# The attention output map as products of rounded parts, with its weights split by GpSimd ahead of three units of the output projection

## The chip, the cores and the metric

The program runs on all 8 cores of one Trainium2 chip, each with a part of the rows. Its time is the device time of the slowest core, in microseconds (us). The engines of a core are TensorE (PE in the profile, PEld its weight loads), VectorE (DVE), ScalarE (ACT), GpSimd (POOL) and SyncE (SP, which issues the loads here).

## The reference

One decoder block for 1024 tokens of width 1024. What matters here is how the two branches meet:

```python
h = rms_norm(x, norm_mix[l])
proj = h @ w_in[l]
q, k, v, qi, ki, wi, u, gates = jnp.split(proj, IN_SPLITS, axis=-1)
...
a = dsa_attention(q, k, v, qi, ki, wi)          # (B, S, 512): top-256 keys of each query
p = multiscale_pool(u, w_pool_group[l], pool_scale[l])
g_attn, g_pool = jnp.split(jax.nn.sigmoid(gates), N_BRANCHES, axis=-1)
merged = g_attn * (a @ w_branch_attn[l]) + g_pool * (p @ w_branch_pool[l])
x = x + merged @ w_out[l]
h2 = rms_norm(x, norm_ffn[l])
x = x + (jax.nn.silu(h2 @ w_ffn_gate[l]) * (h2 @ w_ffn_up[l])) @ w_ffn_down[l]
```

The change is in how `a @ w_branch_attn` is computed (512 inputs, 1024 outputs).

## The kernel before

Each core has 128 rows. The order on each engine is written out by hand; engines meet through semaphores. All large weights come as units of 128 x 2048 fp32 (1 MB) through a ring of 11 slots in SBUF, loaded by SP in a fixed order: SP loads unit n once the count `weights_used`, which PE raises when it has used a unit up, has reached n - 10. The units that matter are ba.0 and ba.1 (the attention map; ba.0 holds input chunks 0 and 1, ba.1 chunks 2 and 3), then wo0.0, wo1.0, wo0.1, wo1.1 (the output projection, `output(j, k)`, j the half of the columns, k the half of the inputs), then those of the feed-forward part.

A product in full precision is done in one of two ways: as one fp32 product, which shows as two matmul records, or as three products of rounded parts (fp32r): high x high, high x low and low x high, one record each. High is the number rounded, low is what is left. For the weights of the feed-forward part ScalarE rounds a unit into one of four tiles `high` and VectorE subtracts (`remainder`, which writes over the unit in its ring slot as `ring_lo`). For the four units of the output projection GpSimd does both (`output_parts(n)`: L483 a cast, L485 a subtraction); their high parts lie in `high[0]`, `wo_hi1`, `high[1]`, `wo_hi3`. The attention map uses the unit as it came, with the fp32 product (`branch`, L788).

Attention runs in eight units u of 4 heads and 32 rows times a number of keys. For each, PE makes the logits, VectorE the row maximum, ScalarE the exponential, PE turns the probabilities (`turn_probs`), multiplies by the values (`values`, L968), VectorE scales (`scaled`, L1270), PE turns the 64-wide heads (`turn_heads`, L974), and VectorE copies them out of PSUM to `attn_t` in two copies (`attn_out`, L1279). `values(u)` waits for `attn_out(u - 2)`, because it writes the same PSUM bank. The map's chunks 0 and 1 (units 0 to 3 fill them) stand among the last units, one chunk and column half at a time; chunks 2 and 3 follow behind the last `attn_out`: four chunk and half pairs in a row.

Behind it VectorE's row is: `remainder(0)` (L1124, ring_lo<-ring,high 128x2048), for each half j the multiply by the gate (L1313, from PSUM), the add of `m_pool` (L1316, both inputs in SBUF), and between and behind them `merged_low` (L1124, from PSUM) and `remainder(1)`. PE turns each half of `merged` (`turn_merged`), ScalarE rounds it, and PE runs `output(0, 0)`, turn of half 1, `output(1, 0)`, `output(0, 1)`, `output(1, 1)` (L1037, L1038, L1041).

Of the kernel before, what the change touches and what calls it, by code (L numbers as in the profile page):

```python
# [7 lines left out]
F32 = mybir.dt.float32  # L8
F32R = mybir.dt.float32r
# [9 lines left out]
P = 128  # L19
# [74 lines left out]
def hybrid_block(nc):  # L94
# [14 lines left out]
    with ExitStack() as ctx:  # L109
# [107 lines left out]
        probs_t = sb("probs_t", [P, HG * 2, NT, P])  # L217
        attn_t = sb("attn_t", [P, KA, P])
        sign_out = probs[:, 1, :]
# [10 lines left out]
        assert place["at"] <= after_h  # L230
        wo_hi = [high[:, 0, :], wo_hi1[:], high[:, 1, :], wo_hi3[:]]

        place["at"] = shared
# [74 lines left out]
        gateh_done, gatel_done = sem("gateh_done"), sem("gatel_done")  # L308
        lastlo_done = sem("lastlo_done")
        lg_done, ri_done, gated_done = sem("lg_done"), sem("ri_done"), sem("gated_done")  # L310
        engines = ctx.enter_context(nc.Block())
# [66 lines left out]
        def _(pool):  # L378
# [101 lines left out]
            def output_parts(n):  # L480
# [4 lines left out]
                pool.tensor_tensor(ring_lo[:, slot, :], ring[:, slot, :], wo_hi[n].bitcast(F32), ALU.subtract).then_inc(wol_done, 1)  # L485

            pool.wait_ge(ql_done, 1)
            used(pool, "gp0.0")
            output_parts(0)
            pool.wait_ge(bias_done, 2)  # L490
            pool.wait_ge(group_done, 1)
            output_parts(1)
            pool.wait_ge(gpool_done, 4)
            for j in range(2):
                cols = slice(j * HALF, (j + 1) * HALF)
                pool.wait_ge(bpool_done, j + 1)
                pool.tensor_tensor(m_pool[:, cols], m_pool[:, cols], g_pool[:, cols], ALU.mult).then_inc(mpool_done, 1)
            output_parts(2)
            used(pool, "ga1.1")
            output_parts(3)  # L500
# [238 lines left out]
        def _(pe):  # L739
# [219 lines left out]
            def values(u):  # L959
# [3 lines left out]
                if u < 2:  # L963
                    pe.wait_ge(bpool_done, u + 1)
                else:
                    pe.wait_ge(attn_done, 2 * (u - 1))
                for c in range(n):
# [7 lines left out]

            def attn_chunk(c):
                return attn_t[:, c, :]

# [20 lines left out]
            for u in range(len(UNITS)):  # L999
                turn_probs(u)  # L1000
                if u + 2 < len(UNITS):
                    products(u + 2)
                    distances(u + 2)
                elif u < last_unit:
                    pe.wait_ge(attn_done, 2 * FIRST_GROUP)
                    branch("ba", OUT_BANKS[0], 0, attn_chunk, slice(0, 1))
                else:
                    branch("ba", OUT_BANKS[0], 0, attn_chunk, slice(1, 2))
                if u >= 1:
                    values(u - 1)  # L1010
                if u >= 2:
                    turn_heads(u - 2)
            branch("ba", OUT_BANKS[1], 1, attn_chunk, slice(0, 1))
            values(last_unit)
            turn_heads(last_unit - 1)
            branch("ba", OUT_BANKS[1], 1, attn_chunk, slice(1, 2))
            turn_heads(last_unit)
            pe.wait_ge(attn_done, 2 * len(UNITS))
            branch("ba", OUT_BANKS[0], 0, attn_chunk, slice(2, 4)).then_inc(ba_first, 1)
            branch("ba", OUT_BANKS[1], 1, attn_chunk, slice(2, 4))  # L1020

# [100 lines left out]
        def _(dve):  # L1122
# [150 lines left out]
            def attn_out(u):  # L1273

                k, g = UNITS[u]
                src = ps[0:HD, 6 + u % 2, P:2 * P].rearrange("p (j o r) -> p o j r", o=2, r=RUN)
                dve.wait_ge(turned_done, u + 1)
                for o in range(2):
                    nc.vector.tensor_copy(attn_t[o * HD:(o + 1) * HD, 2 * g:2 * g + 2, k * RUN:(k + 1) * RUN],  # L1279
                                          src[:, o]).then_inc(attn_done, 1)  # L1280

# [151 lines left out]
```

## Time and profile before

| | us |
|---|---|
| timed runs | 255.1 and 255.67, median 255.38 |
| the profiled execution | 253.89 |
| its span, slowest core (core 2) | 252.1 |
| spans of all cores | 248.8 to 252.1 |
| busy in the span: PE, DVE, ACT, POOL | 237.6, 194.2, 155.3, 80.7 |

The span goes from the first to the last instruction of a core; the profiled execution's own time has 1.8 us around it. Times of instructions are from the span's start. A line number is that of the kernel before.

### The profile page before, as it was taken

To read this page: it belongs to the slowest core of one execution; us is meant where nothing else is said; L and a number is where in the kernel's file an instruction comes from. 1 tells how busy PE (TensorE), PEld (TensorE's weight loads), DVE (VectorE), ACT (ScalarE), POOL (GpSimd) and SP (SyncE) were. 2 spreads that over 40 slices of the span, in tenths; PEclk is the share of its full clock that TensorE was granted. 3 is DMA by queue.
4 is the path that set the end of the run, shared out by engine and by line. 5 is a ranking of instruction groups with operands and counts; after the bars stand their busy time and mean duration, and the time that the engine had idled before them with its cause. 6 is when DMAs were issued, how large, how long until landed. Compare 5 with 4: busy or idle time off the path is not lost.

```text
span 252.1 us, 3408 instructions; the slowest of 8 cores (248.8 to 252.1 us)
## 1 busy us (share of the span) xinstructions
PE 237.6 (94%) x1154; PEld 185.3 (74%) x1154; DVE 194.2 (77%) x321; ACT 155.3 (62%) x264; POOL 80.7 (32%) x75
## 2 busy tenths in 40 slices
PE   6699999999999988978999899999999999999994
PEld 5699999856947443437974587888888888888873
DVE  2568975999888888974635765698898889888972
ACT  2258647656887877546545045887669766966640
POOL 2013245005989889459990000300000000000040
PEclk9589999999999999999999999999999999999999
DMA  5995999999999999993002779999999999991002
GB/s 98 305 259 174 302 303 199 341 344 347 342 333 348 346 334 342 396 337 148 3 0 62 272 204 290 320 346 342 346 342 341 354 330 338 348 357 82 0 0 83
DMA packets 11329, 65.27 MB, mean 259 GB/s; under 512 B 1520, under 2 KB 2544, under 8 KB 4272
## 3 DMA queue, kind: packets, MB, share of 16 engines
q1 hardware_dynamic: 10736, 64.54, 77.3%
q10 hardware_dynamic: 576, 0.52, 0.9%
q8 instruction: 9, 0.15, 0.2%
q14 instruction: 8, 0.07, 0.1%
HBM read 64.53 MB, written 0.52 MB: 258 GB/s over the span
## 4 chain that ended last, share of the span: by engine, by line
PE 67%; DVE 22%; issue 3%; ACT 3%; DMA 3%; SPq 0%; DVEq 0%
DVE reached L1209 10%; PE ps L803 9%; PE ps L1079 8%; PE ps L1084 8%; PE ps L1080 8%; PE ps L1057 4%; PE ps L1058 4%; PE ps L1059 4%; PE ps L742 3%; PE ps L968 3%; PE ps L788 3%; DMA w_key_sb<-w_key 3%; PE ps L777 3%; DVE flip_word L1225 3%; DVE threshold L1227 3%
## 5 line engine op out<-in xcount | busy, mean ns | idle before, releaser
L1124 DVE TENSOR_TENSOR ring_lo<-ring,high 128x2048 fp32r<-128x2048 f32 (+1 forms) x34 | 75.2, 2233 | 12.1 <-ACT high L700 12.1
L700 ACT ACTIVATE high<-ring 128x2048 fp32r<-128x2048 f32 x33 | 62.0, 1909 | 3.1 <-PE ps L1041 3.1
L1079 PE MATMUL ps<-high,h_hi 128*128 128x512 f32 x88 | 35.4, 402 | 0.0
L1080 PE MATMUL ps<-ring_lo,h_hi 128*128 128x512 f32 x88 | 34.3, 390 | 0.0
L507 POOL TENSOR_TENSOR ring_lo<-ring,high 128x1024 fp32r<-128x1024 f32 x1 | 2.9, 2909 | 81.6 <-ACT high L700 81.6
L580 ACT ACTIVATE probs<-scores,threshold 128x464 f32<-128x464 f32 x31 | 21.2, 683 | 12.7 <-DVE threshold L1227 8.7
L803 PE MATMUL ps<-w_key_sb,x_t 128*128 128x192 f32 x128 | 25.3, 357 | 3.3 <-DVE w_key_sb L1139 3.3
L753 PE MATMUL ps<-ring,h_t 128*128 128x512 f32 x64 | 28.1, 592 | 0.0
L1209 DVE TENSOR_SCALAR_CACHE_REDUCE reached<-scores,threshold 128x560 uint8<-128x560 f32 (+1 forms) x32 | 26.0, 811 | 1.2
L803 PEld LDWEIGHTS ps<-w_key_sb,x_t 128*128 128x128 f32 x128 | 23.1, 209 | 4.0 <-issue 3.9
L1084 PE MATMUL ps<-high,h_lo 128*128 128x512 f32 x88 | 23.6, 390 | 0.0
L753 PEld LDWEIGHTS ps<-ring,h_t 128*128 128x128 f32 x64 | 12.0, 190 | 13.6 <-issue 13.4
L1084 PEld LDWEIGHTS ps<-high,h_lo 128*128 128x128 f32 x88 | 16.5, 188 | 3.4
L1079 PEld LDWEIGHTS ps<-high,h_hi 128*128 128x128 f32 x88 | 16.5, 188 | 3.2
L1080 PEld LDWEIGHTS ps<-ring_lo,h_hi 128*128 128x128 f32 x88 | 16.6, 188 | 3.2
L731 ACT ACTIVATE act_hi<-ps 128x256 fp32r<-128x256 f32 x11 | 4.2, 384 | 22.6 <-PE ps L742 22.6
L1057 PE MATMUL ps<-high,act_hi 128*128 128x512 f32 x44 | 17.6, 399 | 0.5 <-DVE act_lo L1124 0.5
L1058 PE MATMUL ps<-ring_lo,act_hi 128*128 128x512 f32 x44 | 17.4, 396 | 0.0
L1059 PE MATMUL ps<-high,act_lo 128*128 128x512 f32 x44 | 17.4, 395 | 0.0
L777 PE MATMUL ps<-h_t,ring 128*128 128x128 f32 (+4 forms) x128 | 16.5, 286 | 0.0
L777 PEld LDWEIGHTS ps<-h_t,ring 128*128 128x128 f32 x128 | 16.3, 191 | 0.3
L1150 DVE TENSOR_REDUCE x_sqr<-x_sq 128x128 f32<-128x1024 f32 x8 | 15.4, 1941 | 1.2 <-ACT x_sq L539 1.2
(193 smaller groups left out, 444.2 us busy)
## 6 DMA issues: line engine op xcount, KB each, us to landing
ring<-w_ring SPq DMA_DIRECT2D x55, 1024.0 KB, 12.1
x_t<-x_tiles SPq DMA_DIRECT2D x7, 512.0 KB, 7.0
x_own<-x_rows SPq DMA_DIRECT2D x2, 512.0 KB, 12.1
w_key_sb<-w_key SPq DMA_DIRECT2D x4, 192.0 KB, 7.4
x_t<-x_tiles ACTq DMA_DIRECT2D x4, 128.0 KB, 6.5
out<-merged SPq DMA_DIRECT2D x2, 256.0 KB, 2.1
m_pool<-x_halo SPq DMA_DIRECT2D x1, 256.0 KB, 13.3
inv_count_sb<-inv_count SPq DMA_DIRECT2D x1, 256.0 KB, 18.1
```

What stands on the lines that cost most here:

```text
L700: act.activation(high[:, (f + 2) % HIGH, :], ring[:, n % RING, :], ACT.Copy).then_inc(hi_done, 1)
L753: last = nc.tensor.matmul(dst, stationary(c), wide(f"{name}.{c // 4}")[:, c % 4, :], start=c == 0, stop=c == n - 1)
L777: last = nc.tensor.matmul(dst, wide(f"{name}.{c // 4}")[:, c % 4, cols], moving(c), start=c == 0, stop=c == KD - 1)
L803: last = nc.tensor.matmul(ps[:, 4 + t % 4, 0:3 * HD], x_t[:, t % 4, c, :], w_key[:, c, :], start=c == 0, stop=c == KD - 1)
L1057: nc.tensor.matmul(dst, s_hi, m_hi, start=first, stop=False)
L1058: nc.tensor.matmul(dst, s_hi, m_lo, start=False, stop=False)
L1059: return nc.tensor.matmul(dst, s_lo, m_hi, start=False, stop=last)
L1079: nc.tensor.matmul(dst, h2_hi[:, 4 * k + c, :], hi[:, c, :], start=k == 0 and c == 0, stop=False)
L1080: nc.tensor.matmul(dst, h2_hi[:, 4 * k + c, :], lo[:, c, :], start=False, stop=False)
L1084: last = nc.tensor.matmul(dst, h2_lo[:, 4 * k + c, :], hi[:, c, :], start=False, stop=k == 1 and c == 3)
L1124: return nc.vector.tensor_tensor(dst, a, b, ALU.subtract)
L1209: nc.vector.tensor_scalar(reached[:, cols], scores[:, cols], value, first, compare, ALU.add, accum_out=into[:]).then_inc(counted, 1)
```

## The change

The attention map becomes three products of rounded parts. The eight fp32 products of PE (four chunks by two column halves) become 24 fp32r products (`out_map`). VectorE writes each attention unit twice: the rounded values to `attn_hi` (the two copies, now with rounding), and two subtractions more, from PSUM and `attn_hi`, to `attn_lo`. What waited for the copies (`values`, the map's chunks) now waits for these subtractions (`attnlo_done`). The units ba.0 and ba.1 are split by GpSimd (`branch_parts(k)`, a cast and a subtraction each), with their high parts in `high[1]` and `wo_hi3`, which are the homes of the third and fourth unit of the output projection. These two are therefore split once PE has used ba.0 and ba.1 up.

```diff
+            def branch_parts(k):
+                slot = AT[f"ba.{k}"] % RING
+                landed(pool, AT[f"ba.{k}"])
+                pool.tensor_copy(ba_hi[k], ring[:, slot, :]).then_inc(bah_done, 1)
+                pool.wait_ge(bah_done, k + 1)
+                pool.tensor_tensor(ring_lo[:, slot, :], ring[:, slot, :], ba_hi[k].bitcast(F32), ALU.subtract).then_inc(bal_done, 1)
...
-            output_parts(1)
+            branch_parts(0)
+            used(pool, "ga1.1")
+            branch_parts(1)
             pool.wait_ge(gpool_done, 4)
...
+            output_parts(1)
+            used(pool, "ba.0")
             output_parts(2)
-            used(pool, "ga1.1")
+            used(pool, "ba.1")
             output_parts(3)
...
-                    pe.wait_ge(attn_done, 2 * (u - 1))
+                    pe.wait_ge(attnlo_done, 2 * (u - 1))
...
-            def attn_chunk(c):
-                return attn_t[:, c, :]
+            def out_map(j, part):
+                cols = slice(j * HALF, (j + 1) * HALF)
+                dst = ps[:, OUT_BANKS[j], :]
+                for c in range(KA)[part]:
+                    k = c // 2
+                    pe.wait_ge(bah_done, k + 1)
+                    pe.wait_ge(bal_done, k + 1)
+                    hi, lo = (chunks(a, 2)[:, c % 2, cols] for a in (ba_hi[k], ring_lo[:, AT[f"ba.{k}"] % RING, :]))
+                    nc.tensor.matmul(dst, attn_hi[:, c, :], hi, start=c == 0, stop=False)
+                    nc.tensor.matmul(dst, attn_hi[:, c, :], lo, start=False, stop=False)
+                    last = nc.tensor.matmul(dst, attn_lo[:, c, :], hi, start=False, stop=c == KA - 1)
+                    if j and c % 2:
+                        last.then_inc(weights_used, 1)
+                return last
...
-            branch("ba", OUT_BANKS[1], 1, attn_chunk, slice(1, 2))
+            out_map(1, slice(1, 2))
             turn_heads(last_unit)
-            pe.wait_ge(attn_done, 2 * len(UNITS))
-            branch("ba", OUT_BANKS[0], 0, attn_chunk, slice(2, 4)).then_inc(ba_first, 1)
-            branch("ba", OUT_BANKS[1], 1, attn_chunk, slice(2, 4))
+            pe.wait_ge(attnlo_done, 2 * len(UNITS))
+            out_map(0, slice(2, 4)).then_inc(ba_first, 1)
+            out_map(1, slice(2, 4))
...
-                    nc.vector.tensor_copy(attn_t[o * HD:(o + 1) * HD, 2 * g:2 * g + 2, k * RUN:(k + 1) * RUN],
-                                          src[:, o]).then_inc(attn_done, 1)
+                    nc.vector.tensor_copy(attn_hi[own[o]], src[:, o]).then_inc(attn_done, 1)
+                for o in range(2):
+                    dve.wait_ge(attn_done, 2 * u + o + 1)
+                    minus(attn_lo[own[o]], src[:, o], attn_hi[own[o]].bitcast(F32)).then_inc(attnlo_done, 1)
```

GpSimd's instructions from the first unit of the output projection to the end, in the kernel before (`wo_hi_128` is `wo_hi1`, `wo_hi_129` is `wo_hi3`; `w_landed7` to `w_landed10` are the ring slots of wo0.0 to wo1.1):

```order
61 L483 CAST high<-ring 128x2048 [waits w_landed7,weights_used,ql_done]
62 L485 TENSOR_TENSOR ring_lo<-ring,high 128x2048 [waits woh_done]
63 L483 CAST wo_hi_128<-ring 128x2048 [waits w_landed8,group_done,bias_done]
64 L485 TENSOR_TENSOR ring_lo<-ring,wo_hi_128 128x2048 [waits woh_done]
65 L497 TENSOR_TENSOR m_pool<-m_pool,g_pool 128x512 [waits bpool_done,gpool_done]
66 L497 TENSOR_TENSOR m_pool<-m_pool,g_pool 128x512 [waits bpool_done]
67 L483 CAST high<-ring 128x2048 [waits w_landed9]
68 L485 TENSOR_TENSOR ring_lo<-ring,high 128x2048 [waits woh_done]
69 L483 CAST wo_hi_129<-ring 128x2048 [waits w_landed10,weights_used]
70 L485 TENSOR_TENSOR ring_lo<-ring,wo_hi_129 128x2048 [waits woh_done]
```

The same place of the kernel after (`w_landed5` and `w_landed6` are the slots of ba.0 and ba.1):

```order
63 L495 CAST high<-ring 128x2048 [waits w_landed5,group_done,bias_done]
64 L497 TENSOR_TENSOR ring_lo<-ring,high 128x2048 [waits bah_done]
65 L495 CAST wo_hi_129<-ring 128x2048 [waits w_landed6,weights_used]
66 L497 TENSOR_TENSOR ring_lo<-ring,wo_hi_129 128x2048 [waits bah_done]
67 L511 TENSOR_TENSOR m_pool<-m_pool,g_pool 128x512 [waits bpool_done,gpool_done]
68 L511 TENSOR_TENSOR m_pool<-m_pool,g_pool 128x512 [waits bpool_done]
69 L488 CAST wo_hi_128<-ring 128x2048 [waits w_landed8]
70 L490 TENSOR_TENSOR ring_lo<-ring,wo_hi_128 128x2048 [waits woh_done]
71 L488 CAST high<-ring 128x2048 [waits w_landed9,weights_used]
72 L490 TENSOR_TENSOR ring_lo<-ring,high 128x2048 [waits woh_done]
73 L488 CAST wo_hi_129<-ring 128x2048 [waits w_landed10,weights_used]
74 L490 TENSOR_TENSOR ring_lo<-ring,wo_hi_129 128x2048 [waits woh_done]
```

The two map units came in behind the first unit of the output projection, the two `m_pool` products stand behind them, and the third and fourth unit of the output projection (rows 71 to 74) wait for `weights_used`, the third with a new wait.

VectorE's instructions from the last scaling of heads to the second add of `m_pool`, before:

```order
192 L1270 TENSOR_SCALAR heads_out<-ps,row_inv 128x64 [waits ri_done,pv_done]
193 L1279 COPY attn_t<-ps 64x2x32 [waits turned_done]
194 L1279 COPY attn_t<-ps 64x2x32
195 L1279 COPY attn_t<-ps 64x2x32 [waits turned_done]
196 L1279 COPY attn_t<-ps 64x2x32
197 L1124 TENSOR_TENSOR ring_lo<-ring,high 128x2048 [waits hi_done]
198 L1313 TENSOR_TENSOR merged<-ps,g_attn 128x512 [waits ba_first,gattn_done]
199 L1316 TENSOR_TENSOR merged<-merged,m_pool 128x512 [waits mpool_done,gated_done]
200 L1124 TENSOR_TENSOR merged_lo<-ps,merged_hi 128x512 [waits mergedt_done]
201 L1313 TENSOR_TENSOR merged<-ps,g_attn 128x512 [waits weights_used]
202 L1316 TENSOR_TENSOR merged<-merged,m_pool 128x512 [waits mpool_done,gated_done]
```

and after:

```order
198 L1298 TENSOR_SCALAR heads_out<-ps,row_inv 128x64 [waits ri_done,pv_done]
199 L1308 CAST attn_hi<-ps 64x2x32 [waits turned_done]
200 L1308 CAST attn_hi<-ps 64x2x32
201 L1152 TENSOR_TENSOR attn_lo<-ps,attn_hi 64x2x32 [waits attn_done] x2
202 L1308 CAST attn_hi<-ps 64x2x32 [waits turned_done]
203 L1308 CAST attn_hi<-ps 64x2x32
204 L1152 TENSOR_TENSOR attn_lo<-ps,attn_hi 64x2x32 [waits attn_done] x2
205 L1152 TENSOR_TENSOR ring_lo<-ring,high 128x2048 [waits hi_done]
206 L1344 TENSOR_TENSOR merged<-ps,g_attn 128x512 [waits ba_first,gattn_done]
207 L1347 TENSOR_TENSOR merged<-merged,m_pool 128x512 [waits mpool_done,gated_done]
```

Two subtractions came in behind each pair of copies; the rest of the row is as it was.

## Rows read from the trace of the kernel before

**Rows 1.** The page, part 4: the chain that ended last, by engine.

```profile
PE 67%; DVE 22%; issue 3%; ACT 3%; DMA 3%; SPq 0%; DVEq 0%
```

**Rows 2.** Windows of core 2: stretch, length, busy us (instructions), PE clock, DMA share, GB/s.

```profile
129.00:141.00 12.00, 11.24 (x51) 6.38 (x50) 6.43 (x17) 4.58 (x4) 2.87 (x1) 1.00 0.27 88
...
154.00:200.00 46.00, 46.00 (x209) 37.46 (x208) 38.28 (x29) 33.10 (x31) 2.00 (x1) 1.00 1.00 336
```

**Rows 3.** Timeline of PE, core 2: start, duration, line, tiles, idle before.

```profile
129.27 1.12 PE L788 MATMUL ps<-ring,attn_t 128*128 128x512 f32 x2 [0.20 <-DVE attn_t L1279]
...
135.98 0.27 PE L974 MATMUL ps<-ident,heads_out 128*64 128x128 f32 x1
...
136.81 3.70 PE L788 MATMUL ps<-ring,attn_t 128*128 128x512 f32 x8 [0.56 <-DVE attn_t L1279]
...
140.46 0.66 PE L742 MATMUL ps<-ident,merged 128*128 128x128 f32 x4
...
141.89 0.47 PE L1037 MATMUL ps<-high,merged_hi 128*128 128x512 f32 x1 [0.78 <-ACT merged_hi L706]
142.20 0.39 PE L1038 MATMUL ps<-ring_lo,merged_hi 128*128 128x512 f32 x1
142.43 0.40 PE L1037 MATMUL ps<-high,merged_hi 128*128 128x512 f32 x1
...
144.74 0.60 PE L742 MATMUL ps<-ident,merged 128*128 128x128 f32 x4
...
150.64 0.40 PE L1037 MATMUL ps<-wo_hi,merged_hi 128*128 128x512 f32 x1
```

**Rows 4.** Timeline of DVE behind the last attention unit, core 2.

```profile
136.29 0.47 DVE L1279 COPY attn_t<-ps 64x64 f32<-64x64 f32 x2 [0.42 <-PE ps L974]
136.78 2.29 DVE L1124 TENSOR_TENSOR ring_lo<-ring,high 128x2048 fp32r<-128x2048 f32 x1
139.00 0.68 DVE L1313 TENSOR_TENSOR merged<-ps,g_attn 128x512 f32<-128x512 f32 x1
139.71 0.69 DVE L1316 TENSOR_TENSOR merged<-merged,m_pool 128x512 f32<-128x512 f32 x1
```

**Rows 5.** Timeline of POOL at the second output unit and m_pool, core 2.

```profile
109.94 1.89 POOL L483 CAST wo_hi<-ring 128x2048 fp32r<-128x2048 f32 x1 [6.49 <-DVE bias L1254]
111.91 4.55 POOL L485 TENSOR_TENSOR ring_lo<-ring,wo_hi 128x2048 fp32r<-128x2048 f32 x1
116.41 2.54 POOL L497 TENSOR_TENSOR m_pool<-m_pool,g_pool 128x512 f32<-128x512 f32 x2
```

**Rows 6.** Groups by form, DVE: count, busy us, mean ns, idle before.

```profile
L1124 DVE TENSOR_TENSOR qi_st<-ps,qi_st 64x128 fp32r<-64x128 f32 x8 | 2.3, 289 | 2.3 <-ACT qi_st L554 2.1
```

**Rows 7.** Timelines of POOL and DVE at 98 to 104 us, core 2.

```profile
98.90 4.55 POOL L485 TENSOR_TENSOR ring_lo<-ring,high 128x2048 fp32r<-128x2048 f32 x1
...
102.44 1.02 DVE L1234 SCALAR_TENSOR_TENSOR kept_from<-above,step 128x1 f32<-128x1 f32 x1
```

**Rows 8.** Timeline of DVE, core 4.

```profile
102.45 0.16 DVE L1234 SCALAR_TENSOR_TENSOR kept_from<-above,step 128x1 f32<-128x1 f32 x1
```

**Rows 9.** Timelines of POOL and DVE in the tail, core 2.

```profile
241.92 0.69 DVE L1124 TENSOR_TENSOR ring_lo<-ring,high 128x512 fp32r<-128x512 f32 x1 [1.08 <-ACT high L700]
...
241.97 2.91 POOL L507 TENSOR_TENSOR ring_lo<-ring,high 128x1024 fp32r<-128x1024 f32 x1 [81.62 <-ACT high L700]
...
242.97 0.48 DVE L1354 SCALAR_TENSOR_TENSOR act_nat<-ps,rs,silu 128x256 f32<-128x256 f32 x1 [0.35 <-ACT silu L724]
243.37 2.05 DVE L1124 TENSOR_TENSOR ring_lo<-ring,high 128x512 fp32r<-128x512 f32 x1
```

**Rows 10.** The page, part 2: DMA busy tenths in 40 slices of the span.

```profile
DMA  5995999999999999993002779999999999991002
```

**Rows 11.** Core 4: a timeline row of PE, and windows with the granted clock.

```profile
100.83 0.79 PE L938 MATMUL ps<-k_hi,q_st 128*128 128x512 f32 x1 [2.71 <-ACT pool_t L625]
...
101.00:104.00 3.00, 3.00 (x6) 0.50 0.97 347
```

More of the change, by code:

```diff
@@ L217, in hybrid_block @@
         probs_t = sb("probs_t", [P, HG * 2, NT, P])
-        attn_t = sb("attn_t", [P, KA, P])
+        attn_hi = sb("attn_hi", [P, KA, P], F32R)
         sign_out = probs[:, 1, :]
@@ L231, in hybrid_block @@
         wo_hi = [high[:, 0, :], wo_hi1[:], high[:, 1, :], wo_hi3[:]]
+        ba_hi = [high[:, 1, :], wo_hi3[:]]
+        place["at"] = match_at
+        attn_lo = sb("attn_lo", [P, KA, P], F32R)
+        assert place["at"] <= after_match
         place["at"] = shared
@@ L309, in hybrid_block @@
         lastlo_done = sem("lastlo_done")
+        bah_done, bal_done, attnlo_done = sem("bah_done"), sem("bal_done"), sem("attnlo_done")
         lg_done, ri_done, gated_done = sem("lg_done"), sem("ri_done"), sem("gated_done")
@@ L1004, in _ @@
                 elif u < last_unit:
-                    pe.wait_ge(attn_done, 2 * FIRST_GROUP)
-                    branch("ba", OUT_BANKS[0], 0, attn_chunk, slice(0, 1))
+                    pe.wait_ge(attnlo_done, 2 * FIRST_GROUP)
+                    out_map(0, slice(0, 1))
                 else:
-                    branch("ba", OUT_BANKS[0], 0, attn_chunk, slice(1, 2))
+                    out_map(0, slice(1, 2))
                 if u >= 1:
@@ L1012, in _ @@
                     turn_heads(u - 2)
-            branch("ba", OUT_BANKS[1], 1, attn_chunk, slice(0, 1))
+            out_map(1, slice(0, 1))
             values(last_unit)
             turn_heads(last_unit - 1)
-            branch("ba", OUT_BANKS[1], 1, attn_chunk, slice(1, 2))
+            out_map(1, slice(1, 2))
             turn_heads(last_unit)
-            pe.wait_ge(attn_done, 2 * len(UNITS))
-            branch("ba", OUT_BANKS[0], 0, attn_chunk, slice(2, 4)).then_inc(ba_first, 1)
-            branch("ba", OUT_BANKS[1], 1, attn_chunk, slice(2, 4))
+            pe.wait_ge(attnlo_done, 2 * len(UNITS))
+            out_map(0, slice(2, 4)).then_inc(ba_first, 1)
+            out_map(1, slice(2, 4))
             def turn_merged(j):
@@ L1277, in attn_out @@
                 dve.wait_ge(turned_done, u + 1)
+                own = [(slice(o * HD, (o + 1) * HD), slice(2 * g, 2 * g + 2), slice(k * RUN, (k + 1) * RUN)) for o in range(2)]
                 for o in range(2):
-                    nc.vector.tensor_copy(attn_t[o * HD:(o + 1) * HD, 2 * g:2 * g + 2, k * RUN:(k + 1) * RUN],
-                                          src[:, o]).then_inc(attn_done, 1)
+                    nc.vector.tensor_copy(attn_hi[own[o]], src[:, o]).then_inc(attn_done, 1)
+                for o in range(2):
+                    dve.wait_ge(attn_done, 2 * u + o + 1)
+                    minus(attn_lo[own[o]], src[:, o], attn_hi[own[o]].bitcast(F32)).then_inc(attnlo_done, 1)
             row_maximum(0)
```

## The prediction

> **What bounds the kernel now.** I read the chain that ended last first: the tensor engine (PE) holds most of it and VectorE (DVE) most of the rest [rows 1]. Then the windows: from 154 us on PE is busy for all of the 46.00 us shown and loses only a few us at the very end, so whatever delays the start of the feed-forward part delays the end of the kernel one for one. In 129 to 141 us PE is not full (11.24 of 12.00), and GpSimd (POOL) has only 2.87 us of work left there [rows 2]. So the question is when PE gets through four places: the last eight fp32 records of the attention map (136.81), the turn of the first half of merged (140.46), its first output products (141.89) and the turn of the second half (144.74) [rows 3]. On DVE the same stretch is a tight row of instructions: two copies of the last unit, a remainder of 2.29 us, the multiply by the gate, the add of m_pool [rows 4]. POOL splits the four units of the output projection early, from 109.94 on, and is through before DVE comes to this row [rows 5].
>
> **PE's own work, a gain.** One map chunk is one fp32 product now, two records: eight of them, four chunks, take 3.70 us, 0.93 each [rows 3]. The products of rounded parts in the output projection are spaced 0.23 us (142.20 to 142.43) [rows 3], so three are 0.69: 0.24 less per chunk. Eight chunks give 1.9 us in sum. Half of it, 0.93, lies in the last four chunks, on the path; the rest lies among waits.
>
> **DVE's two more instructions for each attention unit, a loss.** Two copies of a unit take 0.47 [rows 4]. The two subtractions that are added have 64 partitions by 64 elements. The nearest row is the 64x128 subtraction at 0.289 [rows 6], and the copies of the same size are 0.23 each. I take 0.45 for a pair, between 0.40 and 0.58. In the first units the wait for a new row maximum hides them. From unit 3 on they don't hide: the first chunk, the value products of units 6 and 7 and the last four chunks now wait for the subtractions too. Followed through row by row: first chunk 129.27 to 129.72; value products of unit 6 +0.4, since the cheaper chunk gives back a little and the next pair takes it again; value products of unit 7 +0.8; turn of the last heads 135.98 to 136.6; copies of unit 7 behind the subtractions of unit 6 at 137.1; last four chunks 136.81 to 138.07, which is +1.3 [rows 3]. They end at 140.85 instead of 140.5, and the first pair of them (which lets DVE multiply) at 139.5. DVE is the later one there: its remainder starts at 138.0.
>
> If nothing else happened, the multiply would start at 140.25 instead of 139.00 [rows 4] and everything behind it would be 1.25 us later. This is the sum without POOL.
>
> **POOL's splits, moved.** Each is a cast of 1.89 and a subtraction of 4.55 [rows 5]. It does two units more: from 109.94 on the two map units (6.5 each), then the two m_pool products (2.54), then the second output unit, until 131.9. The reads of these are all long landed: POOL's cast at 109.94 already waits for no transfer. PE wants the map's parts at 129.7 and has them at 116.4 and 122.9. The products m_pool slide from 116.4 to 122.9 and are wanted at 139.7: free. What is not free is the third and fourth output unit. Their homes are now occupied by the map's high parts, and they wait until PE has used the first and the second map unit up: for the count that comes at the end of the chunk behind the last value products, 135.98 before and 136.6 now, and for the one at the end of the map, 140.85. So POOL casts at 136.7 to 138.6, wants to subtract at 138.65, and does the same for the fourth unit behind it. By themselves they would end at 143.1 and 149.6, and PE wants them at 147.9 and at 150.64 [rows 3] plus the delay: in time. But they now stand beside DVE's remainder and its adds.
>
> **What DVE and POOL do to each other.** The trace shows it at two places. At 102.44 DVE runs a 128x1 instruction with two inputs in SBUF; it takes 1.02 us and ends at 103.46, just when POOL's subtraction (98.90 + 4.55 = 103.45) ends [rows 7]; on a core whose POOL was through by then the same instruction takes 0.16 [rows 8]. In the tail DVE's 128x512 subtraction takes 0.69; POOL's 128x1024 one, started at 241.97 while that runs, ends 2.27 us (half of 4.55) after DVE's end at 242.61; and DVE's next, issued at 243.37, takes 2.05 and ends 0.54 after POOL's end. In between DVE's product with an input in PSUM takes 0.48 as if alone [rows 9]. So two subtractions out of SBUF exclude each other for the length of an instruction, the one that started first wins, and DVE's instructions with one input in PSUM (the copies, the new subtractions, the multiply, merged_lo) are free of it. The remainder and the add of m_pool have both inputs in SBUF.
>
> The Trainium skill, "SBUF — State Buffer", section "Who interferes with whom", has the same as a rule: a DVE instruction with two SBUF inputs contends with a GpSimd instruction that reads SBUF, and whichever issues first holds the pair for its whole length. By that rule the cast counts as well, since it reads SBUF; no row here shows a cast beside such an instruction. With the cast counted the sum below is +8.5, without it +7.3.
>
> **The sum.** I take the cast as excluding too: the nearest row is POOL's subtraction, which reads the same ring slot. DVE's remainder is issued at 138.0 and waits for the cast's end: 138.55 to 140.8. POOL's third subtraction was due at 138.65 and runs 140.8 to 145.35. The multiply (PSUM) runs at 140.8; the add waits until 145.35 and ends at 146.0, where it was 140.4. PE turns merged at 146.05, +5.6. POOL's fourth cast runs 146.0 to 147.9 and its subtraction 147.95 to 152.5. DVE meanwhile waits for the turn (0.7) and ScalarE's rounding (0.65) and then runs merged_lo and the multiply (0.65 each), so the second add is issued at 148.7: too late by 0.7. It waits until 152.5 and ends at 153.15. PE has done the first output unit (from 147.5, 1.43 behind the turn as before, for 2.85 us) at 150.3 and waits; it turns the second half at 153.2 instead of 144.74 [rows 3]: +8.5. Behind it POOL is through, and the rest of DVE's row follows at its old distances, so nothing is added. The loads of ring units wait for the same counts and so come 0.6 us later at first, while their users come 8.5 later; the transfers end in the 37th of 40 slices (near 228 us) [rows 10], and the last unit is split from 241.97 on [rows 9]. Nothing is gained there either, as PE's 46 full microseconds were not waiting for data [rows 2].
>
> PE idles for 5.2 us (140.85 to 146.05) where it idled little. On core 4 an idle time of 2.71 us is followed by a granted clock of 0.50, 1.2 GHz, in all of 101 to 104 us [rows 11]. Half speed over 3.2 us costs 1.6. Here the first output unit would be the slow one, and it has 2.9 us to spare before the second add: hidden. Only if the clock stays down or falls again by 153.2 does it cost up to 1.6. I take 0, and keep 1.6 as an end.
>
> The profiled execution took 253.89 us for a span of 252.1; with 8.5 it is 262.4. The two timed runs are 255.1 and 255.67, median 255.38, 1.5 above the profiled one. Forecast: 255.4 + 8.5 = 263.9.
>
> **Rivals.**
> 1. The waits lock out less: the second add gets in before POOL's fourth subtraction (it misses by 0.7 with the cast excluded, by 1.8 without). Then PE turns at 150.3 (+5.6), but the remainder behind the add waits for POOL until 153.9, and merged_lo behind it comes at 156.8 where PE wants it at 155.3: +7.1. Chance 0.10. The cast excludes nothing: the third subtraction ends at 144.85, the fourth at 151.4, turn at 152.05: +7.3. Chance 0.10.
> 2. Not slower beyond measure: DVE and POOL don't meet, because the exclusion seen is of other instructions than these. Its place is the add at 140.95; it decides as soon as the add may run beside POOL's subtraction. Then only DVE's pairs count: +1.25, 256.6. Against it: the tail's row is the very remainder instruction, and the 128x1 one shows that even a tiny one waits the full length. Chance 0.10.
> 3. The clock stays at half behind the waits: +8.5 + 1.6 = +10.1, 265.5. Chance 0.08.
> 4. The pairs hide and the cheaper products come through, with no exclusion: 0.9 faster. The row of copies ahead of the last chunks speaks against it. Chance 0.02. That the change does not do what it says is excluded by the order of instructions.
>
> **The numbers.** Forecast 0.60; rivals as above. Range: from 7.1 above the profiled execution (261.0) to 10.1 above the higher timed run (265.8); outside it lie rivals 2 and 4, 0.12. A measurement of this kernel tells about 2% (5.1 us) from no change; all cases with the exclusion are above that, so slower has 0.87, same 0.12, and a hundredth is left for faster.
>
> **What would show it.** In the profile after: DVE's first add of m_pool lasts over 4 us instead of 0.69 and ends with POOL's third subtraction; the second lasts near 4 and ends with the fourth; PE has an idle time of about 5 us ahead of the first turn, waiting for merged, and one of 2 to 3 ahead of the second; the last four chunks take 2.8 instead of 3.70 and start 1.3 later. If the adds take 0.69 each, rival 2 is right. I am wrong in size if POOL's casts start elsewhere than right behind the two counts.

## The result, and the profile after

The changed kernel took 264.6 us in the median of 13 runs (263.2 to 279.6), the kernel before 255.29 in the median of 10 (254.25 to 256.52). The ratio is 1.035, with a 95% interval of 1.033 to 1.038: slower by 9.3 us, where 8.5 was forecast. In some runs of these kernels the cores of one die ran at a lower granted clock and took some per cent longer, and the ratios leave those runs out. The profiled execution took 265.08 us; its slowest core is core 0, with a span of 263.3. The selection ahead of attention ends at different times on different cores, so I count from the end of the second bias instruction on each core. The table has the range over eight cores (of after without core 0, whose clock was 0.50 in 110 to 112 us, at the start of attention, and which is 0.4 to 1.0 later at each place).

| us behind the end of the bias | before | after |
|---|---|---|
| last four chunks of the map start | 26.9 to 27.2 | 29.5 to 29.8 |
| turn of merged, first half | 30.6 to 30.8 | 37.1 to 37.4 |
| turn of merged, second half | 34.9 to 35.1 | 44.05 to 44.35 |
| end of the span | 142.2 to 142.7 | 151.6 to 152.0 |

Next to nothing is lost or won behind the second turn: the +9.3 is there already. On core 4 alone 0.3 is lost.

The chain that ended last, page of after, part 4, against [rows 1]: VectorE's share grew from 22 to 27%.

```profile
PE 62%; DVE 27%; issue 4%; DMA 3%; ACT 3%; SPq 0%; DVEq 0%
```

The timeline of DVE on core 0, against [rows 4]:

```profile
140.73 0.47 DVE L1152 TENSOR_TENSOR attn_lo<-ps,attn_hi 64x64 fp32r<-64x64 f32 x2
141.23 2.70 DVE L1152 TENSOR_TENSOR ring_lo<-ring,high 128x2048 fp32r<-128x2048 f32 x1
143.85 0.68 DVE L1344 TENSOR_TENSOR merged<-ps,g_attn 128x512 f32<-128x512 f32 x1
144.56 4.28 DVE L1347 TENSOR_TENSOR merged<-merged,m_pool 128x512 f32<-128x512 f32 x1
...
151.28 0.68 DVE L1344 TENSOR_TENSOR merged<-ps,g_attn 128x512 f32<-128x512 f32 x1
152.00 3.80 DVE L1347 TENSOR_TENSOR merged<-merged,m_pool 128x512 f32<-128x512 f32 x1
```

and of GpSimd beside it, against [rows 5]:

```profile
139.89 1.89 POOL L488 CAST high<-ring 128x2048 fp32r<-128x2048 f32 x1 [7.11 <-PE ps L1002]
141.86 6.43 POOL L490 TENSOR_TENSOR ring_lo<-ring,high 128x2048 fp32r<-128x2048 f32 x1
148.24 2.35 POOL L488 CAST wo_hi<-ring 128x2048 fp32r<-128x2048 f32 x1
150.67 4.58 POOL L490 TENSOR_TENSOR ring_lo<-ring,wo_hi 128x2048 fp32r<-128x2048 f32 x1
```

Read the two as one row of turns. DVE's remainder is issued at 141.23, while POOL's cast runs until 141.78, and takes 2.70 instead of 2.29. POOL's subtraction, issued at 141.86, waits for the remainder's end (143.93): 6.43 instead of 4.55. The multiply, which reads PSUM, takes its 0.68 beside it. The add, issued at 144.56, waits for POOL's end at 148.29 and ends at 148.84, 0.55 later. POOL's second cast waits for that end (2.35 instead of 1.89). The second add is issued at 152.00, 1.33 behind POOL's fourth subtraction, and ends at 155.80, 0.55 after it.

PE on core 0, against [rows 3]:

```profile
132.39 0.50 PE L1000 MATMUL ps<-high,attn_hi 128*128 128x512 f32 x1 [0.70 <-DVE attn_lo L1152]
138.38 0.63 PE L984 MATMUL ps<-kv_nat,probs_t 128*128 128x64 f32 x4 [0.54 <-DVE attn_lo L1152]
141.25 0.50 PE L1000 MATMUL ps<-wo_hi,attn_hi 128*128 128x512 f32 x1 [1.32 <-DVE attn_lo L1152]
...
148.90 1.11 PE L758 MATMUL ps<-ident,merged 128*128 128x128 f32 x4 [4.63 <-DVE merged L1347]
150.79 0.77 PE L1065 MATMUL ps<-high,merged_hi 128*128 128x512 f32 x1 [0.78 <-ACT merged_hi L722]
...
155.85 0.66 PE L758 MATMUL ps<-ident,merged 128*128 128x128 f32 x4 [0.59 <-DVE merged L1347]
```

The idle time of about 5 us ahead of the first turn is there (4.63), the one ahead of the second is 0.59 where 2 to 3 was forecast. (The prediction put that sign at 2 to 3 although its own 1.6 us of half clock would have left about 1.3 of the 2.9.) The first turn took 1.11 where 0.66 is usual, and on core 2 a window shows what runs behind it at half clock (columns: length, PE busy, PE clock, DMA share, GB/s of PE's rows alone):

```profile
149.00:151.00 2.00, 2.00 (x6) 0.50 0.00 0
151.00:153.00 2.00, 2.00 (x6) 0.50 0.00 0
```

The clock fell at one more place, which the prediction did not name. On cores 1, 2 and 7 it was 0.50 in most of the last four chunks of the map, and these took 4.5 to 4.6 us from first start to last end; on the other five they took 3.0, and 3.70 before. Two of core 2's twelve products:

```profile
139.17 0.51 PE L1000 MATMUL ps<-wo_hi,attn_hi 128*128 128x512 f32 x1 [1.33 <-DVE attn_lo L1152]
...
140.34 0.63 PE L1000 MATMUL ps<-wo_hi,attn_hi 128*128 128x512 f32 x1
```

In the changed kernel this is hidden behind the adds' waits, as both turns come no later on these cores than on the others.

### The profile page after: what moved, and what is told of

Read it like the earlier page. It is cut to its first block, busy times and chain, and to the rows that moved or that the text cites. A ratio compares the mean times of both kernels' runs of the same rounds, so it can differ in the third digit from the quotient of the medians.

```text
span 263.3 us, 3452 instructions; the slowest of 8 cores (258.3 to 263.3 us)
## 1 busy us (share of the span) xinstructions
PE 241.3 (92%) x1162; PEld 189.7 (72%) x1162; DVE 205.7 (78%) x337; ACT 155.3 (59%) x264; POOL 95.8 (36%) x79
## 4 chain that ended last, share of the span: by engine, by line
PE 62%; DVE 27%; issue 4%; DMA 3%; ACT 3%; SPq 0%; DVEq 0%
DVE reached L1237 9%; PE ps L819 9%; PE ps L1107 8%; PE ps L1112 8%; PE ps L1108 8%; PE ps L1085 4%; PE ps L1086 4%; PE ps L1087 4%; PE ps L984 3%; DVE merged L1347 3%; PE ps L758 3%; DMA w_key_sb<-w_key 3%; PE ps L793 3%; DVE flip_word L1253 3%; DVE threshold L1255 2%
## 5 line engine op out<-in xcount | busy, mean ns | idle before, releaser
L596 ACT ACTIVATE probs<-scores,threshold 128x464 f32<-128x464 f32 x31 | 21.2, 683 | 12.7 <-DVE threshold L1255 8.7
L769 PE MATMUL ps<-ring,h_t 128*128 128x512 f32 x64 | 28.1, 592 | 0.0
```

The source lines that it names most:

```text
L769: last = nc.tensor.matmul(dst, stationary(c), wide(f"{name}.{c // 4}")[:, c % 4, :], start=c == 0, stop=c == n - 1)
```

## The experiments

The ratio of each is to the kernel before on the same chip, from three rounds or five.

**The late splits alone.** In the kernel before:

```diff
+            used(pool, "ba.0")
             output_parts(2)
-            used(pool, "ga1.1")
+            used(pool, "ba.1")
             output_parts(3)
```

> The kernel before with one thing of the change: GpSimd splits the third and the fourth unit of the output projection only once PE has used ba.0 and ba.1 up. The map stays one fp32 product, VectorE has no pairs of subtractions, the map's units are not split. Theory (GpSimd's late splits and VectorE's instructions with two inputs in SBUF exclude each other): cast at 26.2 us behind the end of the bias, the remainder waits for it, the third subtraction runs near 30.3 to 34.7, the first add of m_pool lasts 4 us or more and PE turns merged at +35.2 instead of +30.6; the second add waits for the fourth subtraction, turn at +42.2 instead of +34.9: +7.0 to +7.3 us, about 262.4. Rival (the splits are hidden, the pairs and PE's clock make the change slow): within 1 us of before. Rival (the change is slow by the sum of small waits): 2 to 4 us.

The profiled run took 262.69 us; there is no ratio for this kernel, only places. On seven cores the first turn is at 35.3 to 35.6, the second at 42.3 to 42.7 and the end at 149.7 to 150.8; core 5 comes 1.5 late to the last chunks already and stays so. That is +7.4 at the second turn without a rounded part of the map anywhere. On core 2 DVE's row is

```profile
134.36 3.46 DVE L1125 TENSOR_TENSOR ring_lo<-ring,high 128x2048 fp32r<-128x2048 f32 x1
137.75 0.68 DVE L1314 TENSOR_TENSOR merged<-ps,g_attn 128x512 f32<-128x512 f32 x1
138.46 4.27 DVE L1317 TENSOR_TENSOR merged<-merged,m_pool 128x512 f32<-128x512 f32 x1
```

The remainder takes 3.46 here, as it is issued only 0.57 behind the start of POOL's cast (133.79).

**DVE's pairs alone.** In the kernel before, the subtraction behind each pair of copies, PE still multiplying fp32, but waiting for the subtractions:

```diff
+                for o in range(2):
+                    dve.wait_ge(attn_done, 2 * u + o + 1)
+                    minus(attn_lo[own[o]], src[:, o], attn_t[own[o]]).then_inc(attnlo_done, 1)
-                    pe.wait_ge(attn_done, 2 * (u - 1))
+                    pe.wait_ge(attnlo_done, 2 * (u - 1))
```

> The kernel before with VectorE's two subtractions behind each pair of copies, and PE waiting for them; the map still uses the fp32 copy, so the subtractions' results are used by nothing. Splits as before. The trace after has the last four chunks 2.6 us later behind the bias than before, where I had forecast 1.3, and with chunks that are each 0.24 us cheaper. Theory now (every pair of units 0 to 7 delays something on PE): last chunks +2.7 to +3.4 us later, the whole kernel +2.7 to +3.4, about 258.4. My forecast's own view (the pairs of units 0 to 2 hide under the wait for the row maximum): +1.5 to +2.0. Rival (the 2.6 came from the exclusion): near 0. No add of m_pool lasts over 0.7 in any of them.

257.43 us, ratio 1.010 (1.007 to 1.013). Last chunks 29.6 to 29.85, first turn 33.3 to 33.5, end 144.9 to 145.2 on seven cores. So the pairs make the last chunks 2.7 late, and the adds still take 0.69.

**The change without POOL's late splits.**

```diff
-            used(pool, "ba.0")
-            output_parts(2)
-            used(pool, "ba.1")
-            output_parts(3)
```

> The changed kernel without GpSimd's splits of the third and the fourth unit of the output projection: they are left out, and the products of these units use the high parts that stand in the same tiles (for the low part too), so the output is not the reference's; PE has the same instructions. Theory: both adds last 0.69, the remainder 2.29, PE turns merged at +33.3 and +37.4 behind the end of the bias; of the change's +9.3 us 6.7 to 7.0 go and 2.4 remain, about 257.7. Rival (idle PE and its clock, or the chain through the pairs, carry the most): 261 or more.

257.98 us, ratio 1.011 (1.007 to 1.014); last chunks 29.5 to 29.8 and end 144.8 to 145.8 on all but one core. On core 0, where the clock was 0.50 in most of the last chunks, the first turn is at 34.15 instead of 33.1 to 33.4: without the waits for POOL the half clock there is not hidden. Its DVE row on core 2 is whole:

```profile
138.15 2.29 DVE L1152 TENSOR_TENSOR ring_lo<-ring,high 128x2048 fp32r<-128x2048 f32 x1
140.36 0.68 DVE L1344 TENSOR_TENSOR merged<-ps,g_attn 128x512 f32<-128x512 f32 x1
141.08 0.69 DVE L1347 TENSOR_TENSOR merged<-merged,m_pool 128x512 f32<-128x512 f32 x1
```

These three settle the shares. What is left of the slowdown without the late splits is +2.5, and the late splits alone give +7.4. Together that is 9.9, and the change cost 9.3, because the chain of waits begins with POOL's third cast: from the cast's end to the end of the second add it takes 14.0 us on every core of both kernels, and the rest of the change moves the cast by 1.75 (from 26.35 to 28.1 behind the bias, at the lowest), not by 2.5. And the cheaper products, which this kernel has and the one with the pairs alone has not, are worth 0.16 at the first turn (33.12 against 33.28 at the lowest): DVE's remainder stands between the copies and the multiply whatever PE does.

**The pairs of units 0 to 2 left out.** The second kernel again, with pairs in units 3 to 7 only and PE's counts to match:

```diff
-                for o in range(2):
+                for o in range(2 if u >= 3 else 0):
```

> The kernel before with DVE's pairs of subtractions in units 3 to 7 only; units 0 to 2 have none (PE does not read them, the output is the reference's). The prediction said that the pairs of units 0 to 2 hide under the wait for a row maximum: then this is as e2 with all eight pairs, last four chunks 29.6 to 29.8 us behind the end of the bias, 257.4 us. Rival, from the comparison (every pair is late by itself, 0.3 to 0.45 each, as values of unit 4 were already 1 us late): last chunks 28.5 to 28.8, end 143.8 to 144.1 instead of 145.0, about 256.4 us.

The last chunks start at 28.9 to 29.2, between the two expectations: 0.7 earlier than with all pairs, end 144.1 to 144.7 (257.42 us, ratio 1.007, 1.004 to 1.011). The three first pairs cost 0.7 together. So they don't hide, but they cost less than the rival said. The other five make up the remaining 2.0, 0.4 each.

**PE kept busy ahead of the first turn.** In the changed kernel:

```diff
+            keep_busy(0, 11)
             turn_merged(0)
```

> The changed kernel with 11 dummy products of 128x128 fp32 on PE in its idle time ahead of the first turn of merged, so that the clock isn't taken down there. Theory (the time is set by GpSimd's fourth subtraction, and the half clock is hidden): granted clock 1.00 in the first output unit, which ends 1 us or more earlier, and a time within 0.3 us of the changed kernel. Rival (the half clock costs): 1 to 2 us faster than the changed kernel.

265.86 us, ratio 1.041 (1.038 to 1.044). On core 2 the granted clock is 1.00 in 147 to 155 us, the output products take 0.39 and PE now waits 2.54 for the second add:

```profile
147.62 4.25 DVE L1348 TENSOR_TENSOR merged<-merged,m_pool 128x512 f32<-128x512 f32 x1
...
151.93 0.66 PE L758 MATMUL ps<-ident,merged 128*128 128x128 f32 x4 [2.54 <-DVE merged L1348]
```

The dummy products keep the clock up on four cores (1, 2, 4 and 7). The second turn stays at 44.05 to 44.4 on seven cores, those with full clock among them, since POOL's fourth subtraction still sets the add's end; core 1, the eighth, was late by 1.1 at the last chunks already. So a half clock in the first output unit costs the changed kernel next to nothing. The median is 1.3 above that of the changed kernel, where 0.3 at most was expected; why stays open, as the profiled run's ends (151.5 to 151.9 on seven cores) are those of the changed kernel.

**POOL's two late casts on ScalarE**, which rounds units of the ring anyway:

```diff
+                act.activation(wo_hi[n], ring[:, AT[WO[n]] % RING, :], ACT.Copy).then_inc(woh_done, 1)
```

> The changed kernel with ScalarE, idle here, making the two late casts (third and fourth unit of the output projection); GpSimd keeps the subtractions. Theory (casts exclude too, each of GpSimd's two casts stands in the chain): the remainder takes 2.29 from its issue, the third subtraction follows it, the first add ends 0.4 us or more earlier than in the changed kernel, the fourth subtraction comes directly behind the first add, and the second add ends about 2.3 us earlier: about 7.0 over before, 262.3. Rival (casts don't matter): same as the changed kernel, 264.6.

264.27 us, ratio 1.035 (1.033 to 1.038): as the changed kernel, and a miss. On DVE all went as expected: the remainder is 2.29 again and the second add takes 1.79 to 2.27. But the second turn is at 42.9 to 44.3, where 42.0 was expected. On core 2 the add ended at 152.48 and PE was not there yet:

```profile
150.69 1.79 DVE L1351 TENSOR_TENSOR merged<-merged,m_pool 128x512 f32<-128x512 f32 x1
```

```profile
147.59 1.12 PE L762 MATMUL ps<-ident,merged 128*128 128x128 f32 x4 [4.24 <-DVE merged L1351]
149.48 0.76 PE L1069 MATMUL ps<-high,merged_hi 128*128 128x512 f32 x1 [0.78 <-ACT merged_hi L726]
150.05 0.63 PE L1070 MATMUL ps<-ring_lo,merged_hi 128*128 128x512 f32 x1
...
154.14 0.60 PE L762 MATMUL ps<-ident,merged 128*128 128x128 f32 x4
```

Its output products take 0.63 instead of 0.39. I took this for the half clock coming out from under its cover, and tested it.

**The same with PE kept busy**, the two edits together.

> The kernel with the casts on ScalarE, and eleven small products of ones on PE ahead of the first turn. It asks why e4 gave nothing although its adds ended earlier. Theory (clock): there the first output unit ran at half clock and ended last; with PE kept busy it runs at full clock, so the turn of the second half follows the second add, some 42.0 us behind the end of the bias instead of 42.9 to 44.3, and the end comes near 149.6 instead of 150.3 to 151.8: about 262.5 us, 1.8 under the changed kernel. Rival (something else holds PE there, such as the wait for the rounding or for the weights' low part): turns and end as in e4, 264.3 us.

262.55 us, ratio 1.029 (1.025 to 1.033). On five of eight cores the second turn is at 41.7 to 42.0 and the end at 149.2 to 149.9, as the theory said; core 2 shows it, full clock and a wait of 0.55 for the add:

```profile
149.41 0.40 PE L1069 MATMUL ps<-high,merged_hi 128*128 128x512 f32 x1
...
152.42 0.66 PE L762 MATMUL ps<-ident,merged 128*128 128x128 f32 x4 [0.55 <-DVE merged L1352]
```

On core 3 the eleven products were over 1.79 us before the turn, the clock was 0.50 in 146 to 150, and the second turn came at 43.7. Cores 0 and 7 were late by 1.3 already at the last chunks and then ran the first output unit at 0.63 a product too; their second turn is at 45.0. So the casts are worth 2.3 us at the second turn, but only with the clock.

**POOL's late splits behind both adds.**

```diff
+            pool.wait_ge(merged_done, 2)
             output_parts(2)
```

> The changed kernel with GpSimd's third split held back until both adds of m_pool are done. Theory: the adds take 0.69 each and PE turns merged at +33.3 and +37.4 behind the bias, but now PE waits for the parts: third unit ready near +45, fourth near +53.5, where PE wanted it at +40.8; +11 to +14 us, about 267. Rival (PE does not need the parts for long): 258 to 260.

268.77 us, ratio 1.052 (1.049 to 1.056): adds 0.69, second turn 37.4 on four cores and up to 38.95 on the others, but end +12.7 or more. The time is the same work, waited for by PE elsewhere. On core 2 POOL's third subtraction ends at 155.90 and its fourth at 162.38, and PE goes on right behind each:

```profile
156.00 0.77 PE L1066 MATMUL ps<-high,merged_hi 128*128 128x512 f32 x1 [6.48 <-issue]
...
162.47 0.47 PE L1066 MATMUL ps<-wo_hi,merged_hi 128*128 128x512 f32 x1 [1.69 <-issue]
```

**DVE's first remainder behind the adds**, in the changed kernel.

```diff
-            remainder(0)
             def merged_low(j):
...
-            remainder(1)
+            remainder(0)
             merged_low(1)
+            remainder(1)
             remainder(2)
```

> The changed kernel with VectorE's first remainder (2.29 us) moved behind the second add of m_pool. Theory: the third subtraction starts right behind its cast, 1.9 to 2.2 us earlier, everything in the chain of exclusions follows, and the remainder is hidden under the output projection: 1.9 us faster than the changed kernel, 262.7. Rival (the add comes ahead of the subtraction): 4 us faster. Rival (the remainder is late for the feed-forward part): no gain.

263.44 us, ratio 1.033 (1.030 to 1.037). Turns at 35.2 to 35.5 and 42.2 to 42.5, 1.9 earlier as expected, but the end only 1.1 earlier on five cores (150.5 to 150.8) and 0.2 to 0.6 on three (151.45). The three (cores 4, 6 and 7) ran the first output unit at full clock, idled 2.5 us and then ran the second at 0.63 a product, behind the second turn, where nothing covers it; of the five, cores 0 and 1 ran the first at 0.63, under the wait for the add. What is missing on the five is DVE's: it has two remainders in a row ahead of x_own, and PE waits for that; core 1:

```profile
154.76 4.48 DVE L1152 TENSOR_TENSOR ring_lo<-ring,high 128x2048 fp32r<-128x2048 f32 x2
159.16 0.68 DVE L1358 TENSOR_TENSOR x_own<-ps,x_own 128x512 f32<-128x512 f32 x1
```

```profile
159.89 0.66 PE L758 MATMUL ps<-ident,x_own 128*128 128x128 f32 x4 [0.74 <-DVE x_own L1358]
```

**m_pool added by PE.** PE puts m_pool into the banks of the turn and accumulates the turn of the product on top; DVE's adds are gone:

```diff
+                    nc.tensor.matmul(ps[:, 2 * j, c * P:(c + 1) * P], m_pool[:, j * HALF + c * P:j * HALF + (c + 1) * P],
+                                     ident[:], start=c == 0, stop=False)
-                pe.wait_ge(merged_done, j + 1)
+                pe.wait_ge(gated_done, j + 1)
-                nc.vector.tensor_tensor(merged[:, cols], merged[:, cols], m_pool[:, cols], ALU.add).then_inc(merged_done, 1)
```

> The changed kernel, but the add of m_pool leaves DVE: PE multiplies m_pool by the identity into the PSUM banks of the turn and accumulates the turn of the product on top. DVE's row then has no instruction with two SBUF inputs between the first remainder and the second multiply. Theory (exclusion): first turn 33.6 to 34.5 us behind the end of the bias instead of 37.2, second near 38 instead of 44.2; what is left is the second remainder, which now meets POOL's fourth cast and subtraction behind the second turn and holds merged_lo back: end 146 to 148.5 instead of 151.8, so 258.5 to 261 us. Rival (POOL slows anything of DVE beside it, the multiply with one PSUM input as well): first turn stays near 37, time near 264. Other bound: if PE's eight more fp32 products cost on the path, the first turn comes another 1.6 us later.

262.63 us, ratio 1.0285 (1.025 to 1.032). The second turn is at 38.8 on three cores and up to 40.5 on the others, 3.6 to 5.5 us earlier, and the end 2 to 3.6. The five later cores lost their time ahead of the first turn: on cores 0 and 5 the clock was 0.50 in most of the last chunks, which nothing hides now, and cores 4, 6 and 7 came to these chunks 0.8 to 1.6 late. What else is given back lies behind the second turn; DVE and POOL on core 1:

```profile
146.96 3.47 DVE L1161 TENSOR_TENSOR ring_lo<-ring,high 128x2048 fp32r<-128x2048 f32 x1
150.43 0.69 DVE L1161 TENSOR_TENSOR merged_lo<-ps,merged_hi 128x512 fp32r<-128x512 f32 x1
152.24 4.83 DVE L1161 TENSOR_TENSOR ring_lo<-ring,high 128x2048 fp32r<-128x2048 f32 x1 [1.12 <-ACT high L716]
157.00 0.68 DVE L1364 TENSOR_TENSOR x_own<-ps,x_own 128x512 f32<-128x512 f32 x1
```

```profile
146.40 1.89 POOL L488 CAST wo_hi<-ring 128x2048 fp32r<-128x2048 f32 x1
148.37 6.55 POOL L490 TENSOR_TENSOR ring_lo<-ring,wo_hi 128x2048 fp32r<-128x2048 f32 x1
```

The second remainder waits for the cast, POOL's fourth subtraction for the remainder, the third remainder for the subtraction's end (154.92), and x_own stands behind it: PE waited 1.55.

**And the second remainder behind merged_lo** of the second half.

```diff
-            remainder(1)
             merged_low(1)
+            remainder(1)
             remainder(2)
```

> The kernel with m_pool added by PE, and DVE's second remainder moved behind merged_lo of the second half. Theory: now nothing with two SBUF inputs stands on DVE between the first remainder and the end of POOL's fourth subtraction (near 44 us behind the bias) that PE waits for: turns at 33.6 to 34.5 and 38, end 145 to 146, near 258 us, which is what the kernels without POOL's late splits or without the maps' parts took (258.0 and 257.4). Rival (the fourth subtraction itself becomes late for PE, wanted near 44): end 146.5 to 148, 259.5 to 261 us.

261.94 us, ratio 1.0255 (1.022 to 1.029). Second turn 38.8 on seven cores, but end 148.5 to 150.1 instead of 145 to 146: a miss again. On core 1 the two remainders are now issued at 150.78 and take 6.30 together instead of 4.48, since POOL's subtraction runs until 152.73. x_own comes at 157.00 once more, and PE waits and then runs at 0.63:

```profile
157.73 0.66 PE L758 MATMUL ps<-ident,x_own 128*128 128x128 f32 x4 [1.86 <-DVE x_own L1364]
158.15 0.60 PE L1074 MATMUL ps<-wo_hi,merged_hi 128*128 128x512 f32 x1
158.54 0.63 PE L1075 MATMUL ps<-ring_lo,merged_hi 128*128 128x512 f32 x1
```

**The first output split's subtraction behind the bias**, in the kernel before: it takes away the meeting of [rows 7].

```diff
+                if n == 0:
+                    pool.wait_ge(bias_done, 2)
```

> The kernel before with GpSimd's first subtraction of the output projection (ring_lo<-ring,high of wo0.0) held back until the bias is finished; its cast stays. Theory: VectorE's 128x1 instruction at L1234, which waited up to 1.2 us for that subtraction on cores 0, 2 and 6, takes 0.16 on every core; the cores that were the slowest gain 0.6 to 1.1 us; GpSimd's four splits end 4.6 us later (near +26.5 behind the bias), just ahead of the remainder. Total 0 to 1 us faster. Rival (the splits run into the remainder by a few tenths and the add waits): 0 to 1 slower.

255.01 us, ratio 0.9975 (0.9947 to 1.0004): no difference that can be told. The 128x1 instruction takes 0.16 on all eight cores, where it took 1.21 on core 0, 1.02 on core 2 and 0.65 on core 6:

```profile
101.72 0.16 DVE L1236 SCALAR_TENSOR_TENSOR kept_from<-above,step 128x1 f32<-128x1 f32 x1
```

No kernel of these beats the one before.

## Why the forecast held, and which terms were off

**The exclusion: right, in mechanism and size.** Without the late splits both adds take 0.69 and the second turn is 6.7 us earlier; with the late splits alone +7.4 comes. The further delay between last chunks and first turn was forecast at 4.3 and is 4.0, that from the first to the second turn 2.9 and 2.7. Rival 2 (no meeting, 256.6) is out. Rival 1's first form is out as well: the second add missed POOL's subtraction by 1.3 on core 0, forecast 0.7.

**The cast excludes too: taken by nearness, now shown.** The rows agree: the remainder 2.70 and 3.46 behind a cast, the cast 2.35 behind an add; and with the casts on ScalarE the remainder is 2.29. By the rule of the Trainium skill, "SBUF — State Buffer", section "Who interferes with whom", a DVE instruction with two SBUF inputs contends with any GpSimd instruction that reads SBUF, a cast too. The trace agrees: the remainder took 0.41 us longer where the cast had 0.55 left to run. So the second form of rival 1 (the cast excludes nothing, +7.3) is out as well.

**DVE's pairs: the mis-sized term.** They were to make the last chunks 1.3 later; it was 2.6. The instructions were priced right (0.47 for a pair, forecast 0.45). Wrong was the sentence that in the first units the wait for a new row maximum hides them: leaving them out gave 0.7 back. The rest of the miss is in units 3 to 7, which cost 2.0 where about 1.3 was counted: I let the cheaper chunks of PE give part of the pairs back on the way, and they hardly do (0.16).

**PE's gain: right in the row, nearly nothing on the path.** The last four chunks are shorter on five cores (and longer on the three at half clock), but the multiply waits for the remainder, as the prediction itself said of DVE; the 0.93 "on the path" isn't on it.

**Why 264.6 against 263.9 all the same.** In part by luck, as two errors of opposite sign met. The 1.3 us that the pairs cost beyond the forecast move POOL's third cast too, since it hangs on PE's count: it starts at 28.1 us behind the bias or later, where 26.8 was forecast. But from this cast's end to the end of the second add 14.0 us pass, where the sum has 14.6, because each instruction that had to wait ends sooner behind the other than the sum has it: the remainder 2.15 instead of 2.25, the subtraction 4.36 instead of 4.55, the cast 1.75 instead of 1.9, each add 0.55 instead of 0.65. So 0.7 of the 1.3 remains at the second turn (44.05 at the lowest, 43.3 in the forecast).

**The clock: hidden, as taken, but with no room.** The prediction gave it 2.9 us to spare and priced the half clock at 1.6; that term was too small. On core 4, where it lasts through the whole first output unit, the first product comes 1.89 behind the turn instead of 1.43 and the unit takes 5.26 instead of 2.85: 2.9 in sum, all that there was. The turn there comes 0.25 behind the add's end, where it is 0.05 on core 3. On core 2 the unit ended just when the second add did (the turn at 153.78, the add's end at 153.72). The kernel with PE kept busy shows that full clock changes nothing there; the casts on ScalarE, without and with it, show that half clock becomes the bound once the add is 2 us earlier.

**Behind the second turn nothing was added:** 107.5 us to the end before and after. That held for the change only. In the kernels that make the turns earlier it doesn't: the remainders and POOL's fourth subtraction meet again ahead of x_own, and 0.8 to 3.8 us go there. The places separate DVE's row from the clock. With the first remainder behind the adds the turn of x_own comes 0.8 us later behind the second turn than in the changed kernel on the five cores whose clock was 1.00 there, and the half clock adds 0.8 on the three others. With m_pool added by PE 1.4 to 2.1 go, all of it with the clock at 1.00 from the second turn on. With the second remainder moved too it is 2.3 on seven cores, and on four of them the half clock behind the turn of x_own adds 1.5.

## What to carry to other kernels

Count work moved to GpSimd not by its own due time but by what DVE has with two SBUF inputs in the same microseconds: here 13 us of splits, each in time by itself, cost 6.7 us. Each meeting that is taken away moves to the next such pair in the rows, so follow both engines' rows up to the place where POOL is through. And a small instruction added to every round of a tight loop is not free because its engine waits somewhere in the round: here a pair of 0.47 us cost 0.2 in each of the first three units and 0.4 in each of the other five.

## What was not expected of the hardware

A tiny instruction waits as long as a big one: 128x1 took 1.02 and 1.21 us instead of 0.16, and 2.05 on core 0 of the kernel after, where it was issued at 102.35 and POOL's subtraction ended at 104.39. Its own length doesn't matter. ScalarE's cast of the same 128x2048 tile had 0.58 left to run when DVE's remainder was issued (138.98 + 1.91 against 140.31, core 2) and cost it nothing (2.29), while POOL's with 0.55 left did (2.70). An instruction of DVE with one input in PSUM kept its time beside POOL's subtraction (0.68 for the multiply) and beside its cast (0.47 for a pair of subtractions). When the add ran at last it ended 0.55 after POOL's end in each of the cases, though alone it takes 0.69.
